# A decoder step with q, k and u projected feature-major, rotated across partition halves, and pooled by token sums on VectorE

## The chip, the cores and the metric

The program runs on the eight cores of one Trainium2 chip, the same program on each with its own data, and no data passes between the cores. The metric is device microseconds of the slowest core. The kernel before takes 2168.25 us, the median of 3 runs (2167.82 to 2479.84).

## The reference

One step of a decoder layer. The input h (normed x) is projected into u (pooling), q, k, v and three gates; q and k are rotated; the pooling branch takes a mean over a trailing window of 2, 4, 8 or 16 tokens (one width for each quarter of the channels) minus the token itself; the retention branch goes over chunks of 128 tokens with a running state R; both are merged by gates, projected, and fed to a gated feed-forward with a short convolution. Cut to what matters:

```
u_pool, q, k, v, g_ret, g_a, g_r = split(h @ w_in)
z = window_sum(u_ext, w) / min(w, pos + 1) - u          # per group of channels, w in 2, 4, 8, 16
a = z @ w_pool[g] * pool_scale
q, k = rotary(q, pos), rotary(k, pos) / sqrt(128)       # halves x1, x2: x1 cos - x2 sin, x2 cos + x1 sin
s = (q_c @ k_c.T) * dmask ;  o = s @ v_c + (q_c @ R) * xi ;  R = R * g_c + (k_c * zeta).T @ v_c
o = (o - mean) / sqrt(var + eps)                        # per token and head
m = sigmoid(g_a) * a + sigmoid(g_r) * silu(g_ret) * o ; x1 = x + rmsnorm(m @ w_out) ; ... feed-forward
```

Each core has 1026 prompt tokens (2 of context and 1024) and 128 decode tokens (16 sequences of 8, each with its own state).

## The kernel before

Everything is written by hand: each engine has a program of its own, in order, and semaphores tie them. Five stages follow one another: the state R before the core's tokens (to 145 us on the profiled core), four **pairs of heads** (the variable hp, 145 to 993 us), the output projection, the up-projection and the down-projection. The change is in the stage of the pairs alone.

A pair has a retention part and a gate part. Both follow one table, HP_STEPS, a list of steps made by hp_steps(); all engines walk through the same table in the same order, and each takes from a step what is its own. That table sets the order of the work. On TensorE (lines of the profile): step qk is 16 matmuls of a tile's 128 tokens against 512 columns of weights (L482), va and vb the two halves of v (L491, 8 matmuls each), u 16 matmuls of 256 columns (L500), R the state at the pair's start (L510). The ten token tiles are n = 0 (the decode tokens), 1 (the two context tokens) and 2 to 9. In the rest of this text **turn n** is the stretch of the table that handles tile n.

The attention steps of a tile: tr transposes the rotated q and k (L520, into the half bank 6 of PSUM); ScalarE then scales k by zeta (L814) and copies the transposes (L818). sc makes the scores (L527, the same half bank), VectorE multiplies by the mask (L1103). o makes the output (L537, L539) and, behind it, kv (L546). Then comes what this text calls the **link**: VectorE takes the statistics of o (L1044, L1047, L1050), ScalarE a root (L786), VectorE updates R (L1112), ScalarE copies R (L824), VectorE makes the scale and shift (L1057, L1059), ScalarE normalises o (L794). ot transposes it (L581). z is the pooling: matmuls of u against band matrices (L559 to L570, half bank 6 again), copied by ScalarE (L832).

Between these steps stand the samples, one decode sequence each: cast (ScalarE copies its state, L844; VectorE masks k, L1122), seq (two matmuls, L608; VectorE updates the state, L1128) and, every fourth, qR (L599). States come in and go out over SP's queue; weights come over POOL's.

VectorE rotates q and k of a tile with turn(), four operations (L978, L983, L985, L1077). PSUM is handed on by claim and release in the TensorE program: a step waits until the last user of its half bank has been read. In the gate part 48 groups of matmuls of 384 columns (L623, L637) run through four banks, and VectorE and ScalarE merge the gates.

Of the kernel before, what the change touches and what calls it, by code (L numbers as in the profile page):

```python
# [18 lines left out]
EPS = 1e-6  # L19
# [70 lines left out]

def hp_steps():
# [17 lines left out]
    for n in range(10):  # L109
        steps.append(("qk", n))  # L110
        if n >= 1:
            steps.append(("tr", n - 1))
# [6 lines left out]
        if n >= 1:  # L119
            steps.append(("sc", n - 1))  # L120
        if n >= 2:
            sample(1)
        steps.append(("u", n))
        if n == 0:
            steps.append(("R", 0))
        if n >= 1:
            steps.append(("o", n - 1) if n > 1 else ("sv", 0))
            steps.append(("z", n - 1))
        if n >= 2:
            sample(1)  # L130
        if n == 9:
            steps.append(("ot", 0))
    tail = {2: [("tr", 9)], 3: [("sc", 9)], 4: [("ot", 8), ("o", 9), ("z", 9)], 6: [("ot", 9)]}
# [15 lines left out]
HP_STEPS = hp_steps()  # L149
TA_AFTER_M = {1: 0, 3: 1, 5: 2, 6: 3, 8: 4, 9: 5, 11: 6, 12: 7, 14: 8, 15: 9}  # L150
# [20 lines left out]
def build_program():  # L171
# [10 lines left out]
    sp_in = din("sp", [4, 120, 2, 256])  # L182
# [6 lines left out]
    wu_in = din("wu", [4, 128, 4096])  # L189
# [25 lines left out]
    with es:  # L215
# [190 lines left out]
        def tensor_program(e, w):  # L406
# [67 lines left out]
            for hp in range(4):  # L474
                for step, n in HP_STEPS:
# [813 lines left out]
        def gpsimd_program(e, w):  # L1289
# [430 lines left out]
```

## Time and profile before

| | before |
|---|---|
| median of 3 runs | 2168.25 us |
| span of the profiled execution, slowest core | 2169.6 us |
| TensorE busy | 2112.5 us, 97% |
| VectorE busy | 920.9 us, 42% |
| ScalarE busy | 816.4 us, 38% |
| four retention parts, core 5 | 111.3, 112.1, 112.9, 112.2 us |
| four gate parts, core 5 | 99.8, 100.0, 99.9, 100.1 us |

The profiled execution's own time is known by its span alone; it lies 1.35 us above the median. A matmul's record is longer than the time until the next one may start, so TensorE's busy share hides short waits: how fast it streams is read from the time between starts, that is from runs of the same line in the chain of waits.

### The profile page before, as it was taken

The numbers are of one execution on the slowest core, as the hardware profiler recorded it, in microseconds if no ns is written. First come the engines' busy times: TensorE is split into PE (matmuls) and PEld (weight loads), VectorE is DVE, ScalarE is ACT, GpSimd is POOL, SyncE is SP. The second block draws the span as 40 slices with busy tenths as digits, with TensorE's granted clock in tenths as the row PEclk, the third lists the DMA queues.
The fourth block names the chain that finished last, engine by engine and source line by source line (L and its number), as shares of the span: only waits on it lengthen the run. The fifth ranks groups of instructions, "written<-read, shape, count | busy, mean of one in ns | idle before, by whom it ended". The sixth has DMA issues, their size and how long they took to land.

```text
span 2169.6 us, 33749 instructions; the slowest of 8 cores (2163.4 to 2169.6 us)
## 1 busy us (share of the span) xinstructions
PE 2112.5 (97%) x12672; PEld 1187.4 (55%) x12672; DVE 920.9 (42%) x1689; ACT 816.4 (38%) x1679; POOL 106.1 (5%) x204
## 2 busy tenths in 40 slices
PE   5999999999999999999999999999999999999998
PEld 3455566556555665554445666666666665444443
DVE  3655433543364336433555554545454543000023
ACT  2764421551155125412335555555555553000010
POOL 1000010000000000100000000000000001001000
PEclk9999999999999999999999999999999999999999
DMA  9955383437444644476756434333333436937288
GB/s 150 226 150 144 70 141 63 131 72 129 83 120 81 106 90 121 86 115 141 217 167 126 76 62 72 65 69 68 65 72 62 75 60 127 172 68 136 55 243 285
DMA packets 99740, 247.56 MB, mean 114 GB/s; under 512 B 26470, under 2 KB 62434, under 8 KB 85610
## 3 DMA queue, kind: packets, MB, share of 16 engines
q0 software_dynamic: 28800, 133.95, 36.8%
q1 hardware_dynamic: 68188, 102.01, 15.4%
q10 hardware_dynamic: 2592, 9.44, 1.2%
q8 instruction: 104, 1.70, 0.3%
q14 instruction: 56, 0.46, 0.1%
HBM read 328.68 MB, written 46.35 MB: 173 GB/s over the span
## 4 chain that ended last, share of the span: by engine, by line
PE 89%; DVE 3%; ACT 3%; issue 2%; DMA 2%; DVEq 0%; POOL 0%; SPq 0%; ACTq 0%; POOLq 0%
PE ps L697 31%; PE ps L623 17%; PE ps L713 16%; PE ps L491 6%; PE ps L676 5%; PE ps L500 3%; PE ps L482 3%; PE ps L465 2%; PE ps L440 2%; DMA arena<-wk 1%; ACT arena L794 1%; DVE arena L1044 1%; DMA arena<-arena 1%; PE ps L637 1%; DVE arena L1112 1%
## 5 line engine op out<-in xcount | busy, mean ns | idle before, releaser
L697 PE MATMUL ps<-arena 128*128 128x384 bf16 (+1 forms) x4224 | 687.9, 326 | 1.3 <-DMA arena<-arena 1.3
L697 PEld LDWEIGHTS ps<-arena 128*128 128x128 bf16 x4224 | 413.2, 98 | 275.9 <-issue 1.7
L623 PE MATMUL ps<-arena 128*128 128x384 bf16 (+1 forms) x2304 | 380.2, 326 | 0.0
L713 PE MATMUL ps<-arena 128*128 128x512 bf16 x1584 | 342.2, 379 | 0.4 <-DVE arena L1261 0.4
L623 PEld LDWEIGHTS ps<-arena 128*128 128x128 bf16 x2304 | 224.4, 98 | 147.4 <-issue 0.4
L713 PEld LDWEIGHTS ps<-arena 128*128 128x128 bf16 x1584 | 154.9, 98 | 187.4 <-issue 0.8
L1216 DVE SCALAR_TENSOR_TENSOR arena<-arena 128x1184 f32<-128x1184 f32 x88 | 127.7, 1451 | 267.7 <-ACT arena L931 259.6
L858 ACT ACTIVATE arena<-ps 128x386 f32<-128x386 f32 x144 | 70.0, 492 | 273.1 <-PE ps L623 235.4
L491 PE MATMUL ps<-arena 128*128 128x512 bf16 x640 | 149.2, 379 | 0.0
L482 PE MATMUL ps<-arena 128*128 128x512 bf16 x640 | 144.6, 379 | 0.0
L946 ACT ACTIVATE arena<-ps 128x512 bf16<-128x512 f32 x36 | 21.5, 597 | 298.7 <-PE ps L713 296.7
L1219 DVE SCALAR_TENSOR_TENSOR arena<-arena 128x1184 f32<-128x1184 f32 x88 | 127.7, 1451 | 9.5 <-DVE arena L1216 0.5
L676 PE MATMUL ps<-arena 128*128 128x512 bf16 x576 | 127.3, 385 | 0.0
L1261 DVE TENSOR_TENSOR arena<-ps,arena 128x512 f32<-128x512 f32 x27 | 18.7, 691 | 233.7 <-ACT arena L946 225.1
L482 PEld LDWEIGHTS ps<-arena 128*128 128x128 bf16 x640 | 62.0, 98 | 67.5 <-issue 0.8
L676 PEld LDWEIGHTS ps<-arena 128*128 128x128 bf16 x576 | 56.8, 99 | 69.7 <-issue 3.8
L491 PEld LDWEIGHTS ps<-arena 128*128 128x128 bf16 x640 | 60.7, 98 | 60.9
L916 ACT COPY arena<-ps 128x386 f32<-128x386 f32 x88 | 42.5, 483 | 101.1 <-PE ps L697 99.2
L500 PE MATMUL ps<-arena 128*128 128x256 bf16 x640 | 76.4, 273 | 0.9 <-ACT arena L838 0.9
L924 ACT COPY arena<-ps 128x256 f32<-128x256 f32 x88 | 32.9, 374 | 111.1 <-PE ps L697 111.1
L1235 DVE TENSOR_TENSOR arena<-arena 128x1024 bf16<-128x1024 f32 x44 | 53.9, 1225 | 43.2 <-ACT arena L895 43.2
L895 ACT ACTIVATE arena<-arena 128x1184 f32<-128x1184 f32 x44 | 52.4, 1191 | 45.8 <-DVE arena L1221 42.6
(151 smaller groups left out, 1963.6 us busy)
## 6 DMA issues: line engine op xcount, KB each, us to landing
arena<-wup POOLq DMA_DIRECT2D x44, 1024.0 KB, 8.4
arena<-wg POOLq DMA_DIRECT2D x48, 512.0 KB, 12.0
arena<-wdn POOLq DMA_DIRECT2D x44, 512.0 KB, 8.6
arena<-xall SPq DMA_DIRECT2D x17, 1024.0 KB, 10.6
arena<-sr SPq DMA_DIRECT2D x64, 256.0 KB, 3.6
nr_s<-arena SPq DMA_DIRECT2D x64, 256.0 KB, 2.2
x1d<-arena SPq DMA_DIRECT2D x9, 1024.0 KB, 4.6
arena<-x1d SPq DMA_DIRECT2D x9, 1024.0 KB, 11.8
```

What stands on the lines that cost most here:

```text
L482: ins = e.matmul(PSf(0), lhsT=hT[:, kc, ti * 128:(ti + 1) * 128], rhs=QK[:, kc, :], start=(kc == 0), stop=(kc == 15))
L491: ins = e.matmul(PSf(1), lhsT=hT[:, kc, ti * 128:(ti + 1) * 128], rhs=Vw[:, kc, :], start=(kc == 0), stop=(kc == 15))
L500: ins = e.matmul(PH(4), lhsT=hT[:, kc, ti * 128:(ti + 1) * 128], rhs=Uw[:, kc, :], start=(kc == 0), stop=(kc == 15))
L623: ins = e.matmul(ps[:, bank * 512:bank * 512 + c1 - c0], lhsT=G[i % 6][:, kc, :], rhs=hT[:, kc, 126 + c0:126 + c1], start=(kc == 0), stop= ...
L676: ins = e.matmul(ps[0:nr, (base + nb) * 512:(base + nb + 1) * 512], lhsT=mT[:, kc, c0:c1], rhs=WO[:, kc, nb * 512:(nb + 1) * 512], start=( ...
L697: ins = e.matmul(ps[:, bank * 512:bank * 512 + c1 - c0], lhsT=wb[:, kc, hf * 128:(hf + 1) * 128], rhs=h2T[:, kc, c0:c1], start=(kc == 0), ...
L713: ins = e.matmul(PSf(bank), lhsT=actT[:, kc, 128 * t:128 * t + 128], rhs=DS[down_slot(pc)][:, kc % 4, :], start=(kc == 0), stop=(kc == NJ ...
L858: e.activation(out=(sret, sgr, sga)[wh][:, c0:c1], in_=ps[:, bank * 512:bank * 512 + c1 - c0], func=AF.Sigmoid).then_inc(a_sg.h, a_sg.up(( ...
L895: e.activation(out=cv[(2 * j + 1) % 3], in_=cv[(2 * j + 1) % 3], func=AF.Gelu_apprx_tanh).then_inc(a_gl.h, a_gl.up(j))
L1216: e.scalar_tensor_tensor(out=cc, in0=uu[:, 1:1185], scalar=convtab[:, jidx, 1:2], in1=cc, op0=ALU.mult, op1=ALU.add).then_inc(v_cv.h, v_cv ...
L1219: e.scalar_tensor_tensor(out=cc, in0=uu[:, 0:1184], scalar=convtab[:, jidx, 0:1], in1=cc, op0=ALU.mult, op1=ALU.add).then_inc(v_cv.h, v_cv ...
L1235: e.tensor_tensor(out=actT[:, j, 0:1024], in0=gg[:, 0:1024], in1=vv[:, 0:1024], op=ALU.mult).then_inc(v_cv.h, v_cv.up())
```

## The change

q, k and u are no longer made token tile by token tile. The weights become the stationary operand and the tokens the moving one: step Q (f, c) makes 128 features (f = 0, 1: the two heads' q; 2, 3: k) of one of three column groups c of 384 to 512 tokens in 16 matmuls; step U (cc, c) does the same for 128 channels of u. q and k thus come out transposed, as the scores need them, and k is transposed back (step tr, 2 transposes where 4 were) for kv, now straight from PSUM through ScalarE's scaling by zeta. The rotation works across partition halves: one full multiplication by the cosine, two on 64 partitions by the sine with the halves exchanged, one addition. The band matmuls of z are gone: VectorE adds shifted token rows (window_sum: pair sums doubled hp + 1 times, then a subtraction), as steps z (cc, k) late in the retention part and early in the gate part. The groups Q and U stand partly ahead of the tiles, partly one in each turn behind sc. In a turn the table now reads va n, o n-1, tr n, ot n-2, sample, vb n, sc n, group, sample; before it read qk n, tr n-1, sample, va n, ot n-2, vb n, sc n-1, sample, u n, o n-1, z n-1, sample. Only the steps of the context tile shrink to its 2 tokens.

```diff
-    for n in range(10):
-        steps.append(("qk", n))
...
+    for f in (0, 2, 1, 3):
+        steps.append(("Q", (f, 2)))
+    steps += [("va", 0), ("vb", 0), ("tr", 0), ("R", 0), ("sc", 0)]
+    for i, (f, u) in enumerate([(0, (0, 0)), (2, (1, 0)), (1, (0, 1)), (3, (1, 1))]):
+        steps.append(("Q", (f, 0)))
+        if i == 0:
+            steps.append(("sv", 0))
+        else:
+            sample(1)
+        steps.append(("U", u))
+        sample(1)
+    between = {1: ("Q", (0, 1)), 2: ("Q", (2, 1)), 3: ("Q", (1, 1)), 4: ("Q", (3, 1)), 5: ("U", (0, 2)), 6: ("U", (1, 2))}
+    for n in range(1, 10):
+        steps.append(("va", n))
         if n >= 2:
-            sample(1)
-        steps.append(("va", n))
+            steps.append(("o", n - 1))
+        steps.append(("tr", n))
         if n >= 3:
             steps.append(("ot", n - 2))
+        sample(1)
         steps.append(("vb", n))
-        if n >= 1:
-            steps.append(("sc", n - 1))
...
+        steps.append(("sc", n))
+        if n in between:
+            steps.append(between[n])
             sample(1)
...
+        if n >= 7:
+            steps += [("z", (0, 2 * (n - 7) + k)) for k in range(2) if n < 9 or k == 0]
...
+    tail = {1: [("o", 9)], 2: [("ot", 8)] + [("z", (1, k)) for k in range(5)], 4: [("ot", 9)]}
```

TensorE, the new groups and the steps tr and sc (the claims of half banks 6 and 7 stay):

```diff
+                            ins = e.matmul(ps[:, bank * 512:bank * 512 + c1 - c0], lhsT=QK[:, kc, f * 128:(f + 1) * 128],
+                                           rhs=hT[:, kc, c0:c1], start=(kc == 0), stop=(kc == 15))
+                        ins.then_inc(p_q.h, p_q.up((hp, f, c)))
+                        release((2 * bank, 2 * bank + 1), (v_rot, (hp, f, c)))
...
-                        release((6, 7), (a_T, ("tr", hp, n)))
+                        release((6, 7), (a_kpp, (hp, n)))
                     elif step == "sc":
-                        w.wait_ge(a_T, ("tr", hp, n))
+                        c0, c1 = cols_of(ti)
+                        w.wait_ge(v_rot, (hp, 3, col_group(ti)))
                         claim(6, 7)
```

VectorE, the rotation, and one step of the sums:

```diff
+                        e.tensor_tensor(out=r1[:, 0:nn], in0=src, in1=cst[:, 0, c0:c1], op=ALU.mult).then_inc(
+                            v_rot.h, v_rot.up())
+                        e.tensor_tensor(out=r2[0:64, 0:nn], in0=src[64:128], in1=cst[64:128, 1, c0:c1],
+                                        op=ALU.mult).then_inc(v_rot.h, v_rot.up())
+                        e.tensor_tensor(out=r2[64:128, 0:nn], in0=src[0:64], in1=cst[0:64, 1, c0:c1],
+                                        op=ALU.mult).then_inc(v_rot.h, v_rot.up())
...
+                    e.tensor_tensor(out=wsum[:, lo:lo + np_], in0=src[:, lo:lo + np_], in1=src[:, lo + s:lo + s + np_],
+                                    op=ALU.add).then_inc(v_z.h, v_z.up())
```

POOL's and SP's queues: the weights of u now lie in the last two of the six gate buffers, so the loads of these two gates wait for the pair's last U group, and the loads behind them on POOL's queue (the next q and k, the next gates) with them; the band tables are no longer loaded; the mask has one buffer instead of two and is loaded behind the pair's last scores; np_u stores the last 143 tokens of u once a pair in place of two stores.

How this moves instructions. TensorE, a turn of the kernel before, from the output of the last tile to the transposes of the next (L537, L539 are o, L546 kv, L568 and L570 z, L608 a sample, L482 qk, L520 tr):

```order
L537 MATMUL ps<-arena 128x256
L539 MATMUL ps<-arena 128x256
L537 MATMUL ps<-arena 128x256
L539 MATMUL ps<-arena 128x256
L546 MATMUL ps<-arena 128x256 x2
L568 MATMUL ps<-arena 128x128
L570 MATMUL ps<-arena 128x128
L568 MATMUL ps<-arena 128x128
L570 MATMUL ps<-arena 128x128
L608 MATMUL ps<-arena 128x256 x2
L482 MATMUL ps<-arena 128x512 x16
L520 MATMUL ps<-arena 128x128 x4
```

TensorE, turn 3 of the changed kernel (L525 va and vb, L577, L579 o of the tile before, L586 kv, L558 tr, L599 ot, L626 a sample, L566 sc, L514 the group Q):

```order
L525 MATMUL ps<-arena 128x512 x8
L577 MATMUL ps<-arena 128x256
L579 MATMUL ps<-arena 128x256
L577 MATMUL ps<-arena 128x256
L579 MATMUL ps<-arena 128x256
L586 MATMUL ps<-arena 128x256 x2
L558 MATMUL ps<-arena 128x128 x2
L599 MATMUL ps<-arena 128x2 x4
L626 MATMUL ps<-arena 128x256 x2
L525 MATMUL ps<-arena 128x512 x8
L566 MATMUL ps<-arena 128x128 x2
L514 MATMUL ps<-arena 128x384 x16
```

The 16 matmuls of qk that stood between o and the next step on half bank 6 are gone from there; between o and sc now stand kv, two transposes, ot, a sample and half of v. ScalarE, the same place before (L786 root, L824 copy of R, L794 normalise, L832 copy of z, L814 zeta, L818 copy of the transposes):

```order
L786 ACTIVATE arena<-arena 128x2
L824 CAST arena<-arena 128x512
L794 ACTIVATE arena<-ps,arena 128x256 x2
L832 CAST arena<-ps 128x2x128
L844 CAST arena<-arena 128x512
L814 ACTIVATE arena<-arena 128x128 x2
L818 COPY arena<-ps 128x512
```

and in the changed kernel (L805 root, L861 copy of R, L814 normalise, L854 zeta, which now reads the transposes in half bank 6, L870 copy of ot, L876 cast, L823 copy of v):

```order
L805 ACTIVATE arena<-arena 128x2
L861 CAST arena<-arena 128x512
L814 ACTIVATE arena<-ps,arena 128x256 x2
L854 ACTIVATE arena<-ps,arena 128x128 x2
L870 COPY arena<-ps 128x4x128
L876 CAST arena<-arena 128x512
L823 CAST arena<-ps 128x512
```

The zeta pair of a tile still stands behind the normalisation of the tile before. VectorE in a turn of the changed kernel (L1181 mask, L1149 to L1157 rotation of the group, L1200 and L1206 the sample behind it, L1077 to L1084 statistics of o):

```order
L1181 TENSOR_TENSOR arena<-ps,arena 128x256
L1149 TENSOR_TENSOR arena<-ps,arena 128x384
L1151 TENSOR_TENSOR arena<-ps,arena 64x384
L1153 TENSOR_TENSOR arena<-ps,arena 64x384
L1157 TENSOR_TENSOR arena<-arena 128x384
L1200 TENSOR_SCALAR arena<-arena 128x256
L1206 SCALAR_TENSOR_TENSOR arena<-arena,ps 128x256 x2
L1077 BN_STATS arena<-ps 128x6 x2
L1080 BN_AGGR arena<-arena 128x2 x2
L1084 TENSOR_TENSOR arena<-arena 128x2
```

The rotation and a sample now stand ahead of the statistics; before, the statistics stood ahead of the rotation of the next tile.

## Rows read from the trace of the kernel before

**Rows 1.** Head of the profile's page
```profile
span 2169.6 us, 33749 instructions; the slowest of 8 cores (2163.4 to 2169.6 us)
```

**Rows 2.** Stretches: one retention part, the four's sum, one gate part (length, then busy)
```profile
356.30:468.40 112.10, 108.79 (x749) 64.80 (x749) 59.41 (x176) 48.58 (x111) 4.26 (x8) 1.00 0.49 115
...
sum 448.50, PE 435.49 PEld 259.38 DVE 238.23 ACT 193.08 POOL 19.07; mean PE 108.87 PEld 64.84 DVE 59.56 ACT 48.27 POOL 4.77
...
468.40:568.40 100.00, 99.67 (x629) 60.16 (x627) 32.05 (x53) 27.33 (x54) 6.85 (x13) 1.00 0.51 85
```

**Rows 3.** The chain of waits, in order of time: start us, us, what
```profile
307.62 23.44 PE ps L623 x144
...
365.14 3.49 PE ps L510 x32
368.63 3.45 PE ps L482 x16
...
427.13 0.22 PE ps L608 x2
427.35 1.73 PE ps L491 x8
429.07 0.22 PE ps L581 x4
...
431.79 1.75 PE ps L500 x16
```

**Rows 4.** Timeline of one link and what follows: start us, us, engine, line, [idle before]
```profile
422.05 0.27 PE L539 MATMUL ps<-arena 128*128 128x256 bf16 x1
...
422.50 0.76 DVE L1044 BATCH_NORM_STATS2 arena<-ps 128x6 f32<-128x256 f32 x2 [1.19 <-PE ps L539]
...
422.82 3.62 PE L482 MATMUL ps<-arena 128*128 128x512 bf16 x16
...
425.00 0.28 DVE L1122 TENSOR_SCALAR arena<-arena 128x256 bf16<-128x256 bf16 x1
425.20 0.74 DVE L1128 SCALAR_TENSOR_TENSOR arena<-arena,ps 128x256 f32<-128x256 f32 x2
425.32 1.02 ACT L794 ACTIVATE arena<-ps,arena 128x256 bf16<-128x256 f32 x2
...
426.23 0.37 ACT L832 CAST arena<-ps 128x256 bf16<-128x256 f32 x1
...
426.61 0.69 DVE L978 TENSOR_TENSOR arena<-ps,arena 128x512 f32<-128x512 f32 x1 [0.67 <-PE ps L482]
...
426.74 0.38 PE L520 MATMUL ps<-arena 128*128 128x128 bf16 x4 [0.31 <-ACT arena L832]
...
427.00 0.70 ACT L814 ACTIVATE arena<-arena 128x128 bf16<-128x128 bf16 x2
...
428.14 0.69 DVE L1077 TENSOR_TENSOR arena<-arena 128x512 bf16<-128x512 f32 x1 [0.17 <-DVE arena L985]
```

**Rows 5.** The same timeline, the pair's first link: the transposes behind it
```profile
392.65 0.38 PE L520 MATMUL ps<-arena 128*128 128x128 bf16 x4 [1.10 <-ACT arena L832]
```

**Rows 6.** Groups by line and shape: count | busy us, mean ns | idle before us
```profile
L1150 DVE TENSOR_TENSOR arena<-arena 128x1154 f32<-128x1154 f32 x16 | 21.8, 1361 | 70.4 <-ACT arena L858 70.1
...
L1139 DVE TENSOR_TENSOR arena<-arena,ps 128x384 f32<-128x384 f32 x32 | 17.7, 554 | 53.2 <-ACT arena L858 53.2
```

**Rows 7.** DMA issues of the page: line, count, KB each, us to landing
```profile
arena<-wg POOLq DMA_DIRECT2D x48, 512.0 KB, 12.0
```

**Rows 8.** Idle ahead of TensorE on core 5, and the stretch's granted clock (tenth figure)
```profile
1029.69 0.56 PE L648 MATMUL ps<-arena 2*128 2x2 bf16 x16 [3.17 <-DVE arena L1190]
...
1018.00:1036.00 18.00, 14.82 (x71) 6.28 (x70) 11.81 (x10) 8.37 (x12) 0.54 (x1) 0.81 0.64 175
```

**Rows 9.** The same of core 1, another place
```profile
999.70 0.39 PE L663 MATMUL ps<-arena 128*2 128x512 bf16 x4 [3.03 <-DMA arena<-wo]
...
990.00:1005.00 15.00, 11.97 (x109) 5.63 (x108) 3.03 (x4) 1.42 (x3) 1.05 (x2) 1.00 0.70 142
```

More of the change, by code:

```diff
@@ L149 @@
 HP_STEPS = hp_steps()
+GROUP_BANK = {}
+for _step, _n in HP_STEPS:
+    if _step in ("Q", "U"):
+        GROUP_BANK[_step, _n] = 2 * (len(GROUP_BANK) % 2) if len(GROUP_BANK) < 12 else 0
 TA_AFTER_M = {1: 0, 3: 1, 5: 2, 6: 3, 8: 4, 9: 5, 11: 6, 12: 7, 14: 8, 15: 9}
@@ L289, in build_program @@
         d_qk = [S("d_qk%d" % i) for i in range(2)]
+        d_u = [S("d_u%d" % i) for i in range(2)]
         d_v = [S("d_v%d" % i) for i in range(2)]
         d_g = [S("d_g%d" % i) for i in range(6)]
-        d_mask = [S("d_mask%d" % i) for i in range(2)]
+        d_mask = S("d_mask")
         d_st = [S("d_st%d" % i) for i in range(5)]
@@ L345, in build_program @@
         t2 = V("t2", 2048, F32, "p (h d) -> p h d", h=4)
+        r1, r2 = V("t1", 2048), V("t2", 2048)
+        wsum = V("t1", 4 * EW)
         tk = [V("tk%d" % i, 2048, F32, "p (h d) -> p h d", h=4) for i in range(3)]
-        mask = [V("mask%d" % i, 2048, F32, "p (a h n) -> p a h n", a=2, h=2) for i in range(2)]
-        u = [V("u", 512, BF16, boff=512 * i) for i in range(10)]
+        mask = V("mask", 2048, F32, "p (a h n) -> p a h n", a=2, h=2)
+        ext = V("ext", 4 * EW, BF16, "p (c n) -> p c n", c=2)
+        uo = V("uo", 1144, F32, "p (c n) -> p c n", c=2)
         zT = V("zT", 2 * NF * 2, BF16, "p (c n) -> p c n", c=2)
@@ L351, in build_program @@
         Rbf = V("Rbf", 1024, BF16, "p (h v) -> p h v", h=2)
[L352 to L353 removed]
+        qT = V("qT", 4 * NF, BF16, "p (h n) -> p h n", h=2)
+        kT = V("kT", 5120, BF16, "p (h n) -> p h n", h=2)
         vb = [V("v%d" % i, 1024, BF16) for i in range(2)]
@@ L1454, in sync_program @@
                         load_state(hp, s + 4)
-                w.wait_ge(v_uo, (hp, 9))
-                e.dma_start(out=np_p[:, hp * 256:(hp + 1) * 256], in_=uo[113:128, :]).then_inc(
-                    d_np.h, d_np.up((hp, 9), 16))
+                w.wait_ge(a_u, (hp, 1, 2))
+                e.dma_start(out=np_u[hp], in_=uo.rearrange("p c n -> p (c n)")).then_inc(d_np.h, d_np.up(hp, 16))
+                if hp < 3:
+                    w.wait_ge(v_st, ("S", hp, 9))
+                    e.dma_start(out=mask, in_=mask_in[hp + 1].rearrange("p (a h n) -> p a h n", a=2, h=2)).then_inc(
+                        d_mask.h, d_mask.up(hp + 1, 16))
                 w.wait_ge(v_st, ("R", hp, 9))
@@ L1660 @@
     convtab = np.concatenate([cw, cb_], axis=0).transpose(2, 1, 0).reshape(128, 352)
-    tab = np.ascontiguousarray(np.concatenate(
-        [col16(g_pre_mix), col16(g_pre_ffn), col16(gn_gain), col16(pool_scale), consts, convtab], axis=1))
+    tabs = [np.ascontiguousarray(np.concatenate(
+        [col16(g_pre_mix), col16(g_pre_ffn), col16(gn_gain), col16(pool_scale), consts, convtab, epsc,
+         _ratios(half * 1024)], axis=1)) for half in range(2)]
     gvec = np.stack([A_(g_post_mix), A_(g_post_ffn), A_(g_pre_ffn)], axis=0)
@@ L1667 @@
     in_maps = []
-    band_cache = {}
     for c in cores:
@@ L1711 @@
         y_sample[16 * c:16 * c + 16] = r["y_s"].reshape(16, 8, D)
-        nps[16 * c:16 * c + 16] = r["np_s"]
+        new = r["np_u"].reshape(4, 128, 2, 143).transpose(3, 0, 2, 1).reshape(143, 1024)
+        nps[16 * c:16 * c + 16, 0:7] = r["np_h"]
+        nps[16 * c:16 * c + 16, 7:15] = new[15:].reshape(16, 8, 1024)
         nrs[16 * c:16 * c + 16] = r["nr_s"]
@@ L1715 @@
         if half == 1:
-            npp[b] = r["np_p"]
+            npp[b] = new[:15]
             nrp[b] = r["nr_p"]
```

443 lines of the change are left out of this document (230 added, 213 removed), and 3 rows, old and new, of the table o.

## The prediction

> **What bounds the kernel now.** The head of the page gives the span [rows 1]; the page's busy shares call TensorE full, but its records overlap, so I read the stretches and then the chain of waits. A retention part takes 112.10 us, the four together 448.50 us, a gate part 100.0 us [rows 2]. From the chain, 16 matmuls of 512 columns stream in 3.45 us, 16 of 256 in 1.75, the 32 of R in 3.49, half of v in 1.73, a sample's two or kv's two in 0.22, four transposes in 0.22, and 144 matmuls of a gate's 384 columns in 23.44, that is 0.163 each [rows 3]. The gate part is 576 of these (93.8 us), 24 for pooling (3.9) and some 2 us of tails: TensorE streams there without a hole. In the retention part the stream is 10 x (3.45 + 3.45 + 1.75) = 86.5, R 3.5, and the small steps: transposes 3.8, scores 1.0, o and kv 5.2, z 2.0, samples 3.5, qR 1.3, sv 0.2, together 107.0. So about 5 us per pair are waits. The timeline shows where: the last matmul of o starts at 422.05, the statistics at 422.50, the normalisation ends at 426.34, the copy of z behind it at 426.60, and the transposes, which need that half bank, start at 426.74 [rows 4]. They wait 0.31 us by the records, 0.47 against the stream; the pair's first link waits 1.10 [rows 5], since ScalarE loads the root's function table there. So TensorE is the bound, and the link is already 0.5 us longer than the work laid over it.
>
> **The change, part by part.**
>
> TensorE's stream shrinks. Q moves 2 x 1154 + 2 x 1280 columns where qk moved 10 x 512 (per 16 matmuls): 33.0 us for 34.5. U: 15.9 for 17.5. The second half of the transposes goes (1.1), z (2.0, and 0.2 in the gate part), tr and sc of the last tile move from the gate part into the retention part. That is 101 us for 107, and 0.55 less in each gate part: 6.5 us per pair, 26 in all, if nothing waits.
>
> The turn is where it is decided. Before, z and the 3.45 us of qk lay over the link. Now, as the order rows show, between o of tile n-1 and sc of tile n stand kv 0.22, tr 0.11, ot 0.22, a sample 0.22 and half of v 1.73: 2.5 us [rows 3]. And sc claims the half bank that tr filled, which is free when ScalarE has done the zeta pair, and that stands in ScalarE's program behind the root, the copy of R and the normalisation of tile n-1. From the last start of o the link takes 426.34 - 422.05 = 4.29 us, the zeta pair 0.70, the hand-over 0.14 (426.60 to 426.74) [rows 4]: 5.1 us over 2.6 (2.5 and the last matmul's own 0.11). The zeta pair now reads PSUM: no row has it, its bounds are 0.37 (one z copy of as many elements) and 1.02 (the normalisation pair, twice the width); I take 0.70, the same width and count. Waiting behind sc on TensorE: the group, va and so the next o; the loop closes on itself.
>
> The period, from sc's start T. TensorE: sc 0.11, group 2.61, sample 0.22, va 1.73, o's last start 0.33 later: T + 5.0; statistics could start 0.45 later (422.05 to 422.50), T + 5.45. VectorE has first to rotate the group: that starts 0.17 us after the group's modelled end (422.82 + 3.62 to 426.61), T + 3.05, and takes 2.22 (426.61 to 428.83, as many elements in four operations as now), then the sample 0.94 (425.00 to 425.94) [rows 4]: free at T + 6.25. From there 3.84 (422.50 to 426.34), 0.70 and 0.14: the next sc at T + 10.9. TensorE has 7.6 us of work in it; it waits 0.7 us at the middle sample, which needs VectorE's update, and 2.6 at sc. So turns 2 to 5, which follow Q groups, take 10.9 each. Turns 6 and 7 follow U groups, whose three copies lie on ScalarE in time: 10.4 (a qR in it) and 9.9. Turns 8 and 9 follow no group: o's last start is T + 2.2, the link's end T + 7.3, with 2.75 us of waiting. Their z steps stand ahead of the statistics on VectorE. One sum over 1026 tokens is bounded below by 1.2 (1361 ns for 1154 elements and 554 for 384 make 1.05 ns an element [rows 6]) and with the decode tokens' sum is 1.5. Pair 0 has one sum, pairs 1 to 3 up to four: two of them ahead of turn 8 put it at 8.7, the same in pair 3 ahead of turn 9. Turns 2 to 9: 78.5, 79.9, 79.9, 81.3, and 0.8 for the root's table in three pairs (1.10 less 0.31 [rows 4, 5]): 322 us in all.
>
> The head, up to sc of turn 1: twelve groups, v and R, 45.9 us of stream. VectorE has 2.22 us for a group of 2.61, and 2.22 to 2.8 plus two samples of 0.94 for a Q and U together of 5.3 to 6.2: it fits, with about 2 us where a second sample waits for the first's update. With ot and sc 48.1, or 193 in four pairs. The retention parts then take 515 for 448.5: **+66**.
>
> The gate part loses 0.55 and gains a little: z (1, k) stands on VectorE between the gate results, 3.4 us (pair 0) to 8 (pair 3), and the third gate's bank waits for it: 0, 0, 1.6 and 3.1 us, and 0.6 each for ot of the last tile behind a table load. **+3**.
>
> Costed at nothing: on POOL's queue the loads of gates 4 and 5 now wait for the last U group, and q and k of the next pair behind them; they land in 12.0 us [rows 7], and gate 4 is first used 12 groups (31 us) into the gate part. Uncovered they would cost those 12 us a pair. On SP's queue the mask is loaded a whole gate part ahead of its use, np_u's store has nothing behind it that a turn waits for, and the larger table of the rotation is loaded in the first stage, ahead of all pairs. ScalarE loses ten copies of transposes, ten of z; none is in the link, and z's copy, which was, is replaced by the longer zeta pair.
>
> TensorE's clock. At 1029.69 TensorE on core 5 had been idle 3.17 us, and the stretch around it has a granted clock of 0.81: part of it ran at the 1.2 GHz level, and (1 - 0.81) x 18 = 3.4 us were lost [rows 8]. On core 1 an idle of 3.03 left 1.00, the full 2.4 GHz [rows 9]. The new waits are 2.6 us, 24 in turns 2 to 7 and eight in turns 8 and 9, some of those longer. Bounds: nothing, or 3.4 us for each of 24: 82. I take a sixth of that, 14.
>
> Sum against the profiled execution: 2169.6 + 66 + 3 + 14 = 2253; the median lies 1.35 below the span, so **2251 us**.
>
> VectorE's sine operations use inputs and outputs on different halves. In the rows an operation follows the last by less than its own duration (0.69 long, the next 0.61 after it, as the four together show: 2.22 for 1536 elements). The Trainium skill (VectorE: DVE Perf Modes, "Two Vector instructions with no wait between them") holds an operation until all earlier ones are done when its start quadrant differs from the last one's. No row here shows such an operation. By that rule a rotation would take about 0.2 us more, 0.2 x 16 in the turns, and the sum would be 2254.
>
> **The rivals.**
>
> *The stream decides (not slower).* If ScalarE and VectorE got tile n-1 out of the way within 2.6 us of o, TensorE would stream: 2169.6 - 26, less some 14 of the old waits: 2130 to 2143. For it: the work between the turns is less than before. Against: the link's 4.29 us is made of operations that the change leaves as they are, and the order leaves zeta behind it. It decides from a link of 1.8 us.
>
> *The link is shorter than I read by 1.3 us a turn* (VectorE's rotation and sample done ahead of o, and a quick zeta from PSUM): 32 x 1.3 = 42 less, 2210, within 2%.
>
> *The half-width operations are slow.* If each costs twice its 0.55 us, a rotation takes 1.1 more: 18 us in the 16 turns, and in the head VectorE falls behind the groups by about 3 us a pair: 2281. For it: no row has an operation across partitions. Against: the rows' durations go by elements per partition.
>
> *The clock falls in every wait*: 2239 + 82 = 2320.
>
> **How the numbers follow.** The loop in the turn as worked out, 0.74, with its own range 2225 to 2285; the shorter link 0.08; the stream 0.06; slow half-width operations 0.06; the clock in every wait 0.06. The likeliest gives 2251. From 2205 to 2295 the range holds the first, the second and the fourth, and leaves out the stream and the clock. About 2% (43 us) is what a measurement of this kernel can tell from no change: slower by more than that is 0.86 (0.74, 0.06 and 0.06), within it 0.12, faster 0.02.
>
> **What would show it.** In the changed kernel's profile: retention parts of 127 to 131 us and gate parts of 99 to 103; TensorE waiting 2 to 3 us at sc for ScalarE's zeta pair, eight times a pair; starts of sc 10 to 11 us apart in turns 2 to 7 and 7 to 9 in the last two; a rotation of 2.2 us ending after o; a few short stretches of clock below 1.00. The prediction is wrong if sc waits for less than 1 us, if TensorE waits longest in the head, or if the parts differ from pair to pair by more than the z steps.

## The result, and the profile after

| | before | after |
|---|---|---|
| median | 2168.74 us (4 runs) | 2265.09 us (4 runs) |
| ratio, 95% interval | | 1.044 (1.0426 to 1.0454) |
| span of the profiled execution | 2169.6 us | 2261.5 us |
| four retention parts, core 5 | 448.50 us | 534.70 us |
| four gate parts, core 5 | 399.8 us | 409.10 us |
| granted clock, core 5 | 0.995 | 0.984 |

The median of the kernel before now holds a fourth run; one run of each kernel was slower, with one die at a lower clock, and the ratio leaves it out.

The changed kernel is slower by 4.4%, 14 us above the 2251 forecast and inside its range of 2205 to 2295. All lines below are the changed kernel's unless said otherwise: L514 the group Q, L538 the group U, L525 v, L577 and L579 o, L566 sc, L626 a sample, L641 a gate, L854 ScalarE's zeta pair.

The head of the page, which answers to [rows 1], and two of its costliest groups (count, busy us, mean ns, then the idle time just before them and its releaser):

```profile
span 2261.5 us, 32878 instructions; the slowest of 8 cores (2249.2 to 2261.5 us)
...
L641 PE MATMUL ps<-arena 128*128 128x384 bf16 (+1 forms) x2304 | 383.4, 328 | 6.3 <-DVE arena L1217 6.3
...
L566 PE MATMUL ps<-arena 128*128 128x128 bf16 (+1 forms) x80 | 11.0, 220 | 78.1 <-ACT arena L854 78.1
```

TensorE waits 78.1 us ahead of sc, all of it for ScalarE's zeta pair. The gates wait 6.3 us for VectorE. The stretches that answer to [rows 2], first a retention part and the sum of the four, then three gate parts and the sum of the four (length, busy time of PE, PEld, DVE, ACT and POOL, granted clock, DMA share, GB/s):

```profile
376.90:510.90 134.00, 110.75 (x669) 60.06 (x667) 70.52 (x195) 41.56 (x100) 2.91 (x6) 0.95 0.38 94
...
sum 534.70, PE 440.00 PEld 239.78 DVE 285.34 ACT 165.40 POOL 15.07; mean PE 110.00 PEld 59.95 DVE 71.33 ACT 41.35 POOL 3.77
```

```profile
277.20:376.90 99.70, 98.93 (x618) 59.53 (x614) 35.00 (x51) 24.54 (x47) 7.85 (x15) 1.00 0.51 86
510.90:612.70 101.80, 100.80 (x617) 60.05 (x615) 36.60 (x53) 24.53 (x46) 7.90 (x15) 0.98 0.49 85
...
981.50:1087.00 105.50, 100.88 (x621) 60.07 (x618) 40.02 (x57) 24.53 (x46) 9.36 (x18) 0.98 0.50 88
sum 409.10, PE 399.68 PEld 239.11 DVE 149.71 ACT 98.08 POOL 33.00; mean PE 99.92 PEld 59.78 DVE 37.43 ACT 24.52 POOL 8.25
```

The retention parts are 86.2 us longer, the gate parts 9.3, and the other stages 3.6 shorter: together the 91.9 of the span. The second pair cut at the starts of sc, that is turns 3, 4, 5, 7, 8 and 9 (same columns):

```profile
437.18:449.32 12.14, 9.29 (x51) 4.93 (x52) 6.48 (x20) 3.76 (x11) 0.00 (x0) 0.88 0.29 89
449.32:461.86 12.54, 10.07 (x59) 5.23 (x59) 6.47 (x20) 3.84 (x10) 0.00 (x0) 0.86 0.29 85
461.86:472.91 11.05, 8.10 (x50) 4.45 (x51) 6.58 (x20) 4.25 (x11) 0.00 (x0) 1.00 0.23 72
...
484.87:494.66 9.79, 7.33 (x46) 4.05 (x47) 2.95 (x13) 5.06 (x15) 2.11 (x4) 1.00 0.51 103
494.66:503.46 8.80, 6.40 (x31) 3.00 (x32) 5.38 (x14) 3.23 (x9) 0.00 (x0) 0.81 1.02 147
503.46:510.57 7.11, 4.71 (x31) 2.53 (x32) 2.58 (x10) 3.22 (x9) 0.00 (x0) 1.00 0.81 168
```

Where the granted clock was 1.00 a turn with a Q group takes 11.05 us, one with a U group 9.79, one without a group 7.11. Where it was 0.86 or 0.88 the same kind of turn takes 12.1 to 12.5. The timeline of turn 5, from sc to sc, which answers to [rows 4] (start us, us, engine, line, what, idle before):

```profile
461.86 0.27 PE L566 MATMUL ps<-arena 128*128 128x128 bf16 x2 [2.16 <-ACT arena L854]
461.98 2.76 PE L514 MATMUL ps<-arena 128*128 128x384 bf16 x16
...
464.92 0.56 DVE L1149 TENSOR_TENSOR arena<-ps,arena 128x384 f32<-128x384 f32 x1 [2.26 <-PE ps L514]
...
466.76 0.56 DVE L1157 TENSOR_TENSOR arena<-arena 128x384 bf16<-128x384 f32 x1
466.85 0.27 PE L579 MATMUL ps<-arena 128*128 128x256 bf16 x1
...
467.43 0.74 DVE L1206 SCALAR_TENSOR_TENSOR arena<-arena,ps 128x256 f32<-128x256 f32 x2
...
468.09 0.75 DVE L1077 BATCH_NORM_STATS2 arena<-ps 128x6 f32<-128x256 f32 x2
468.32 0.38 PE L626 MATMUL ps<-arena 128*128 128x256 bf16 x2 [0.35 <-DVE arena L1206]
...
471.24 1.01 ACT L814 ACTIVATE arena<-ps,arena 128x256 bf16<-128x256 f32 x2
472.15 0.62 ACT L854 ACTIVATE arena<-ps,arena 128x128 bf16<-128x128 bf16 x2
...
472.91 0.27 PE L566 MATMUL ps<-arena 128*128 128x128 bf16 x2 [2.49 <-ACT arena L854]
```

With T = 461.86 the last matmul of o starts at T + 4.99 and the statistics at T + 6.23, behind rotation and sample. The normalisation ends 4.16 after that, the zeta pair takes 0.62, and sc starts 0.14 later.

### The profile page after: what moved, and what is told of

The parts are those of the page before. It is cut to its first block, busy times and chain, and to the rows that moved or that the text cites. A ratio compares the mean times of both kernels' runs of the same rounds, so it can differ in the third digit from the quotient of the medians.

```text
span 2261.5 us, 32878 instructions; the slowest of 8 cores (2249.2 to 2261.5 us)
## 1 busy us (share of the span) xinstructions
PE 2118.0 (94%) x12304; PEld 1166.5 (52%) x12304; DVE 990.1 (44%) x1777; ACT 777.2 (34%) x1599; POOL 104.6 (5%) x200
## 4 chain that ended last, share of the span: by engine, by line
PE 84%; DVE 6%; ACT 3%; issue 3%; DMA 2%; DVEq 0%; POOL 0%; ACTq 0%; SPq 0%; POOLq 0%
PE ps L715 30%; PE ps L731 15%; PE ps L641 15%; PE ps L514 6%; PE ps L694 6%; PE ps L525 4%; PE ps L494 2%; PE ps L469 2%; PE ps L538 2%; DMA arena<-xall 1%; DVE arena L1077 1%; ACT arena L814 1%; DVE arena L1190 1%; ACT arena L854 1%; DVE arena L1206 1%
## 5 line engine op out<-in xcount | busy, mean ns | idle before, releaser
L715 PE MATMUL ps<-arena 128*128 128x384 bf16 (+1 forms) x4224 | 687.9, 326 | 1.3 <-DMA arena<-arena 1.3
L715 PEld LDWEIGHTS ps<-arena 128*128 128x128 bf16 x4224 | 413.2, 98 | 275.9 <-issue 1.7
L641 PE MATMUL ps<-arena 128*128 128x384 bf16 (+1 forms) x2304 | 383.4, 328 | 6.3 <-DVE arena L1217 6.3
L731 PE MATMUL ps<-arena 128*128 128x512 bf16 x1584 | 342.2, 379 | 0.4 <-DVE arena L1339 0.4
L641 PEld LDWEIGHTS ps<-arena 128*128 128x128 bf16 x2304 | 225.7, 98 | 156.7 <-issue 10.5
L731 PEld LDWEIGHTS ps<-arena 128*128 128x128 bf16 x1584 | 154.9, 98 | 187.4 <-issue 0.8
L525 PE MATMUL ps<-arena 128*128 128x512 bf16 x640 | 157.5, 392 | 0.1
L514 PE MATMUL ps<-arena 128*128 128x384 bf16 (+2 forms) x768 | 148.9, 352 | 2.4 <-DVE arena L1157 2.0
L694 PE MATMUL ps<-arena 128*128 128x512 bf16 x576 | 126.4, 383 | 0.0
L514 PEld LDWEIGHTS ps<-arena 128*128 128x128 bf16 x768 | 76.2, 102 | 63.6 <-issue 16.1
L525 PEld LDWEIGHTS ps<-arena 128*128 128x128 bf16 x640 | 62.9, 100 | 64.3 <-issue 7.8
L694 PEld LDWEIGHTS ps<-arena 128*128 128x128 bf16 x576 | 56.6, 99 | 69.0 <-issue 2.4
L566 PE MATMUL ps<-arena 128*128 128x128 bf16 (+1 forms) x80 | 11.0, 220 | 78.1 <-ACT arena L854 78.1
L538 PE MATMUL ps<-arena 128*128 128x384 bf16 (+1 forms) x384 | 70.4, 339 | 0.0
## 6 DMA issues: line engine op xcount, KB each, us to landing
arena<-x1d SPq DMA_DIRECT2D x9, 1024.0 KB, 10.1
```

The lines of the kernel that those rows point to most:

```text
L514: ins = e.matmul(ps[:, bank * 512:bank * 512 + c1 - c0], lhsT=QK[:, kc, f * 128:(f + 1) * 128], rhs=hT[:, kc, c0:c1], start=(kc == 0), sto ...
L525: ins = e.matmul(PSf(bank), lhsT=hT[:, kc, ti * 128:(ti + 1) * 128], rhs=Vw[:, kc, :], start=(kc == 0), stop=(kc == 15))
L538: ins = e.matmul(ps[:, bank * 512:bank * 512 + c1 - c0], lhsT=Uw[:, kc, cc * 128:(cc + 1) * 128], rhs=hT[:, kc, c0:c1], start=(kc == 0), s ...
L641: ins = e.matmul(ps[:, bank * 512:bank * 512 + c1 - c0], lhsT=G[i % 6][:, kc, :], rhs=hT[:, kc, 126 + c0:126 + c1], start=(kc == 0), stop= ...
L694: ins = e.matmul(ps[0:nr, (base + nb) * 512:(base + nb + 1) * 512], lhsT=mT[:, kc, c0:c1], rhs=WO[:, kc, nb * 512:(nb + 1) * 512], start=( ...
L715: ins = e.matmul(ps[:, bank * 512:bank * 512 + c1 - c0], lhsT=wb[:, kc, hf * 128:(hf + 1) * 128], rhs=h2T[:, kc, c0:c1], start=(kc == 0), ...
```

## The experiments

Times are medians; each ratio is to the kernel before, run on the same chip.

**ScalarE takes the zeta pair ahead of the link.** One engine's program is reordered, nothing else:

```diff
+ACT_STEPS = list(HP_STEPS)
+for _n in range(2, 10):
+    ACT_STEPS.remove(("tr", _n))
+    ACT_STEPS.insert(ACT_STEPS.index(("o", _n - 1)), ("tr", _n))
...
-                for step, n in HP_STEPS:
+                for step, n in ACT_STEPS:
```

> The changed kernel with one edit on ScalarE alone: in its own program the zeta pair of tile n stands ahead of the root, the copy of R and the normalisation of tile n-1, no longer behind them. TensorE's and VectorE's programs stay as they are. Theory (the wait at sc is the zeta pair behind the link, 20.7 us a pair on core 5): TensorE no longer waits at sc, the granted clock stays up in the turns, and the time falls by 4 x 20.7 = 83 us and some 20 of lost clock, less a few us that come back in the last two turns, where the mask stands on VectorE behind the statistics and the z sums: 2155 to 2185. Rival A (VectorE is the late one: rotation and sample stand ahead of the statistics, so the mask is late and o waits in place of sc): half or less of it, 2205 to 2240, with TensorE waiting 1 to 2 us at o in every turn. Rival B (the clock falls whatever TensorE waits for): about 2182 with a granted clock still near 0.985.

Measured: 2181.28 us, 1.0066 (1.005 to 1.0082), 84 us below the changed kernel by the medians, 81 by the ratios, and inside the theory's 2155 to 2185. Groups of TensorE in this kernel (its core 4; L570 is sc, L529 v, L581 o, L630 a sample):

```profile
L570 PE MATMUL ps<-arena 128*128 128x128 bf16 (+1 forms) x80 | 10.7, 214 | 0.0
...
L529 PE MATMUL ps<-arena 128*128 128x512 bf16 x604 | 147.1, 386 | 13.4 <-ACT arena L827 11.5
...
L581 PE MATMUL ps<-arena 128*128 128x256 bf16 (+1 forms) x72 | 18.3, 280 | 10.5 <-ACT arena L827 10.1
...
L630 PE MATMUL ps<-arena 128*128 128x256 bf16 x128 | 24.5, 272 | 11.6 <-DVE arena L1210 11.2
```

The 78.1 us at sc are gone with VectorE's program unchanged, so they came from the place of the zeta pair in ScalarE's program and not from a late mask of VectorE: rival A falls. The time is the one that rival B named, but with a clock of 0.993 to 0.994 on all cores and not 0.985, so it falls too: the clock came back, and other waits took its place. Some 22 us of new waits stand at v and o. Both wait for L827, ScalarE's copy of v, which now is what stands behind the link; the expectation had only a few us there, behind the mask.

**The group ahead of sc.** In turns 1 to 6 the group moves back over the link, where qk was:

```diff
         steps.append(("vb", n))
-        steps.append(("sc", n))
         if n in between:
             steps.append(between[n])
+        steps.append(("sc", n))
+        if n in between:
             sample(1)
```

> The changed kernel with the group of turns 1 to 6 moved ahead of sc, so that its 2.6 us lie over the link, as those of qk did before. Theory: sc no longer waits in turns 2 to 6 (5.2 us of work over a link and zeta pair of 5.1), but the mask now stands on VectorE behind the rotation of that group, so o waits about 1 us in the four turns with a Q group: 1.1 to 2.2 us a turn gained in 5 turns of 4 pairs, and most of the clock drops of these turns gone: 2195 to 2225. Turns 7 to 9 keep their 2.2 to 2.7 us. Rival (VectorE's rotation paces the turn whatever the order): the turns keep 10.9 us and the time stays at 2255 to 2270.

Measured: 2224.44 us, 1.0261 (1.0244 to 1.0277). The groups for sc, o and v in this kernel:

```profile
L567 PE MATMUL ps<-arena 128*128 128x128 bf16 (+1 forms) x80 | 10.7, 215 | 31.4 <-ACT arena L855 31.4
```

```profile
L578 PE MATMUL ps<-arena 128*128 128x256 bf16 (+1 forms) x72 | 19.0, 288 | 12.1 <-DVE arena L1201 12.1
```

```profile
L526 PE MATMUL ps<-arena 128*128 128x512 bf16 x640 | 157.2, 391 | 13.2 <-ACT arena L824 13.2
```

As expected: 2.6 us of matmuls over the link take the wait at sc from 78.1 to 31.4 (only turns 7 to 9 still wait there), and 12.1 come back at o. The records name the operation right behind the mask on VectorE (L1201). The mask itself stands between the group's rotation and L1201 in VectorE's program, so o waits for the mask, and the mask for the rotation. Another 13.2 come back at v, which the expectation did not have: v waits for ScalarE's copy of v (L824), the wait that the first experiment shows too.

**More work in the waits.** In turns 2 to 9 the first half of v is streamed twice, the first pass thrown away (step vf), the second where TensorE waited:

```diff
-        steps.append(("va", n))
+        steps.append(("vf" if n >= 2 else "va", n))
...
         sample(1)
+        if n >= 2:
+            steps.append(("va", n))
         steps.append(("vb", n))
...
```

> The changed kernel with more work: in turns 2 to 9 the first half of v is streamed twice (8 matmuls of 512 columns, 1.73 us; the first pass is thrown away), the second time between the sample and the second half, where TensorE otherwise waits for the zeta pair. 32 x 1.73 = 55 us more of stream, laid into waits of 2.2 to 2.8 us. Theory (the waits at sc cost their own time and, on top, the clock that falls behind them): sc starts as late as before, TensorE idles 0.4 to 1.1 us ahead of it, the granted clock stays at 1.00 in the turns, and the kernel with more work is the faster one by 15 to 25 us: 2240 to 2250. Rival A (the clock level does not hang on these waits): 2263 to 2270 with a granted clock near 0.985. Rival B (the wait is not at zeta, so the added stream lengthens each turn): up to 2320.

Measured: 2243.82 us, 1.0352 (1.033 to 1.0374): with 55 us more of stream it is 21 us faster than the changed kernel by the medians, 19 by the ratios ((1.044 - 1.0352) x 2168). Its group for sc, and on its core 5 87 us of the second pair and the sum of the four retention parts; then the corresponding stretch of the changed kernel (columns as above, the granted clock is the third figure from the end):

```profile
L568 PE MATMUL ps<-arena 128*128 128x128 bf16 (+1 forms) x80 | 10.6, 212 | 24.3 <-ACT arena L856 24.3
```

```profile
423.00:510.00 87.00, 78.59 (x494) 42.50 (x493) 46.09 (x147) 38.20 (x88) 3.17 (x6) 1.00 0.42 93
...
sum 515.40, PE 474.29 PEld 257.99 DVE 285.32 ACT 165.19 POOL 15.04; mean PE 118.57 PEld 64.50 DVE 71.33 ACT 41.30 POOL 3.76
```

```profile
421.50:511.50 90.00, 68.77 (x408) 36.03 (x409) 44.18 (x144) 35.01 (x87) 2.11 (x4) 0.92 0.43 101
```

The wait at sc shrinks by 53.8 us, as much as was laid in, so the turns are no longer and no shorter by it. What changed is the clock: 1.00 where it was 0.92. The mean of core 5 rises from 0.984 to 0.993, worth 36.2 - 15.7 = 20.5 us ((1 - clock) x span in each), and that is the whole gain. The waits at sc thus cost their 78 us of idle time and about 21 more in clock.

**The sums z (1, k) one gate group later.**

```diff
-    tail = {1: [("o", 9)], 2: [("ot", 8)] + [("z", (1, k)) for k in range(5)], 4: [("ot", 9)]}
+    tail = {1: [("o", 9)], 2: [("ot", 8)], 3: [("z", (1, k)) for k in range(5)], 4: [("ot", 9)]}
```

> The changed kernel with VectorE's sums z (1, k) moved one gate group later: behind the third result of the first gate instead of between its second and third. Theory (the third gate's bank waits for VectorE, which has the sums of up to 8 us ahead of its multiplication): the gate parts of pairs 2 to 4, 101.8, 102.1 and 105.5 us on core 5, fall to 99.3 to 100, with the drop of the clock behind the longest wait: 6 to 10 us in all, 2255 to 2260. Rival (the extra length of the gate parts comes from the tail of the retention part, ot and o of the last tile, or from late weights): 2263 to 2267.

Measured: 2252.2 us, 1.0393 (1.0377 to 1.041): 13 us gained by the medians, 10 by the ratios ((1.044 - 1.0393) x 2168), where 6 to 10 were expected. The gate group of its core 5, and the sum of its four gate parts:

```profile
L641 PE MATMUL ps<-arena 128*128 128x384 bf16 (+1 forms) x2304 | 379.6, 326 | 0.0
```

```profile
sum 399.00, PE 395.91 PEld 238.24 DVE 149.78 ACT 98.11 POOL 33.05; mean PE 98.98 PEld 59.56 DVE 37.44 ACT 24.53 POOL 8.26
```

The 6.3 us of waits are gone, and the gate parts are 10.1 us shorter, the clock's share included. The rival falls: the tail of the retention part is where it was, and all four gate parts now take 99.7 to 99.8 us.

**The copy of v ahead of the normalisation.** ScalarE's program of the first experiment, with one step more moved:

```diff
-    ACT_STEPS.insert(ACT_STEPS.index(("o", _n - 1)), ("tr", _n))
+    _i = ACT_STEPS.index(("o", _n - 1))
+    ACT_STEPS.remove(("vb", _n))
+    ACT_STEPS[_i:_i + 1] = [("tr", _n), ("o", _n - 1), ("vb", _n), ("on", _n - 1)]
...
```

Here vb is the copy of v, and the new step on is the normalisation, taken out of step o.

> The kernel of e1_zeta_first (2181 us) with one more edit on ScalarE: the copy of v of tile n stands ahead of the normalisation of tile n-1, right behind the copy of R. Theory (what is left in the turns of e1 is the copy of v behind the link: in pair 2 on core 5 the next tile's v waits 0.2 to 0.5 us in three turns and 2.14 in one, and o waits 0.70 and 1.37 in the last two): these waits go, with the one drop of the clock behind the longest, 5 to 7 us a pair: 2153 to 2163. Rival (VectorE's mask, behind the link there, is what is late): o and v wait as before, 2176 to 2184.

Measured: 2168.04 us, 1.0005 (0.9995 to 1.0015): 13 us gained where 18 to 28 were expected. The groups for v, a sample and o in this kernel:

```profile
L532 PE MATMUL ps<-arena 128*128 128x512 bf16 x640 | 150.1, 379 | 0.0
...
L633 PE MATMUL ps<-arena 128*128 128x256 bf16 x128 | 24.4, 272 | 13.9 <-DVE arena L1214 13.9
L584 PE MATMUL ps<-arena 128*128 128x256 bf16 (+1 forms) x72 | 17.6, 272 | 6.9 <-ACT arena L821 6.9
```

The wait at v is gone, so its cause is shown. Of the 10.5 at o 6.9 are left under another name: o now waits for L821, the normalisation, which was pushed behind the copy and frees o's half banks. The samples wait 2.3 us more. My expectation had counted both as gained.

**The rotation without the exchange of halves.**

```diff
-  r2[0:64, 0:nn], in0=src[64:128], in1=cst[64:128, 1, c0:c1]
+  r2[0:64, 0:nn], in0=src[0:64], in1=cst[0:64, 1, c0:c1]
-  r2[64:128, 0:nn], in0=src[0:64], in1=cst[0:64, 1, c0:c1]
+  r2[64:128, 0:nn], in0=src[64:128], in1=cst[64:128, 1, c0:c1]
```

> The changed kernel with the two sine operations of the rotation kept within their half of the partitions (first half to first half, second to second): q and k are then rotated wrongly, in the same number of operations and elements. In the changed kernel the four operations of a group of 384 columns start 0.59, 0.59 and 0.65 us apart, each only when the one ahead has ended, and a rotation takes 2.39 us. Theory A (it is the change of partition half between one operation and the next that holds them): the first sine operation, which now begins on the same partitions as the cosine ahead of it, starts 0.48 to 0.52 after it, the second, which begins on the other half, still 0.59 after the first; a rotation takes about 2.3. Theory B (an operation on 64 partitions, or one out of PSUM, has these distances by itself): all distances stay. The time stays within 5 us of 2265 either way. By the Trainium skill (VectorE: DVE Perf Modes, 'Two Vector instructions with no wait between them') theory A holds, since an operation waits there for all earlier ones when its start quadrant is another than that of the one before.

Measured: 2260.13 us (one run). A rotation of the changed kernel, then one of this kernel:

```profile
454.20 0.56 DVE L1149 TENSOR_TENSOR arena<-ps,arena 128x384 f32<-128x384 f32 x1 [4.07 <-PE ps L514]
454.79 0.56 DVE L1151 TENSOR_TENSOR arena<-ps,arena 64x384 f32<-64x384 f32 x1
455.38 0.55 DVE L1153 TENSOR_TENSOR arena<-ps,arena 64x384 f32<-64x384 f32 x1
456.03 0.56 DVE L1157 TENSOR_TENSOR arena<-arena 128x384 bf16<-128x384 f32 x1
```

```profile
451.46 0.56 DVE L1149 TENSOR_TENSOR arena<-ps,arena 128x384 f32<-128x384 f32 x1 [4.09 <-PE ps L514]
451.94 0.54 DVE L1151 TENSOR_TENSOR arena<-ps,arena 64x384 f32<-64x384 f32 x1
452.51 0.56 DVE L1153 TENSOR_TENSOR arena<-ps,arena 64x384 f32<-64x384 f32 x1
453.17 0.56 DVE L1157 TENSOR_TENSOR arena<-arena 128x384 bf16<-128x384 f32 x1
```

Only the first sine operation starts earlier, 0.48 after the cosine where it was 0.59. The second, which changes the half, still starts 0.03 after the first has ended, as before. A rotation takes 2.27 where it took 2.39, and by the medians on core 5 the first distance shrinks by 0.11 to 0.12 in the rotations of all column groups. Theory A holds. An operation on 64 partitions lasts as long as one on 128 (0.56 us).

**Without the waits.** The kernel of the fifth experiment, with the middle sample behind the second half of v and z (1, k) as in the fourth:

```diff
-        sample(1)
         steps.append(("vb", n))
+        sample(1)
```

> The kernel of e5_vcopy_early with two edits more: the middle sample of each turn stands behind the second half of v instead of ahead of it, and VectorE's sums z (1, k) stand behind the first gate's third result, as in e4_z_behind (which gained 13 us). Theory (with the waits gone the smaller stream decides, as the rival 'the stream decides' had it): 12 to 13 us from the gate parts and 0.3 to 0.7 us in five turns of each pair, 6 to 14 us in all: 2130 to 2143, faster than the kernel before by 1 to 2%. Rival (VectorE, with 7.2 us of work in a turn of 7.6 to 8, paces the turns now): 2144 to 2155, no faster than the kernel before by more than 1%.

Measured: 2152.55 us, 0.993 (0.9917 to 0.9944). This lies in the rival's range, but by the records for another reason than the rival's: o still waits 6.9 us for ScalarE's normalisation and qR 3.9 for a cast, while the samples wait 7.1 for VectorE, down from 13.9, most of it in the head:

```profile
L633 PE MATMUL ps<-arena 128*128 128x256 bf16 x128 | 24.6, 273 | 7.1 <-DVE arena L1214 7.1
L584 PE MATMUL ps<-arena 128*128 128x256 bf16 (+1 forms) x72 | 17.6, 272 | 6.9 <-ACT arena L821 6.9
...
L624 PE MATMUL ps<-arena 128*32 128x256 bf16 x128 | 6.4, 277 | 3.9 <-ACT arena L884 3.9
```

**The head's samples ahead of the rotation.** VectorE's program alone:

```diff
+VEC_STEPS = list(HP_STEPS)
+for _f in (2, 1, 3):
+    _i = VEC_STEPS.index(("Q", (_f, 0)))
...
+    VEC_STEPS[_i:_j] = VEC_STEPS[_i + 1:_j] + VEC_STEPS[_i:_i + 1]
```

> The kernel of e7_no_waits with one edit on VectorE alone: in the head, the sample that follows a Q group is taken ahead of that group's rotation. Theory (in the head TensorE waits 0.93 and 1.01 us at two samples a pair, and 0.46 ahead of a group, because the update of the sample ahead stands behind a rotation of 2.4 to 2.8 us): 1.5 to 2.4 us a pair go, 6 to 10 us below e7_no_waits. Rival (the rotation then ends too late for the bank that the next but one group wants): no more than 2 us below e7_no_waits.

Measured: 2148.39 us, 0.9914 (0.9901 to 0.9926), the fastest version found, 0.9% below the kernel before. The groups of Q and of a sample in this kernel, and the sum of its retention parts (core 5):

```profile
L528 PE MATMUL ps<-arena 128*128 128x384 bf16 (+2 forms) x768 | 138.2, 335 | 5.2 <-DVE arena L1172 4.8
...
L640 PE MATMUL ps<-arena 128*128 128x256 bf16 x128 | 24.6, 274 | 0.3 <-DVE arena L1221 0.3
```

```profile
sum 428.40, PE 411.56 PEld 233.35 DVE 280.70 ACT 159.51 POOL 15.04; mean PE 102.89 PEld 58.34 DVE 70.17 ACT 39.88 POOL 3.76
```

The samples' wait falls from 7.1 to 0.3, but Q waits 5.2 where it waited 2.4 in the version ahead, since the later rotation frees its bank later: 4 us gained of the 6 to 10 expected, so both theories had a part.

**Another bank for o of tile 8, and an earlier cast.**

```diff
+def o_half(n):
+    return 8 if n == 8 else 10
...
-                        claim(10, 11)
+                        ob = o_half(n)
+                        claim(ob, ob + 1)
...
+ACT_STEPS.remove(("cast", 15))
+ACT_STEPS.insert(ACT_STEPS.index(("on", 4)), ("cast", 15))
```

> The kernel of e8_no_waits_head (2148 us) with two edits more: the output o of tile 8 goes to the half banks 8 and 9, which the samples no longer need by then, instead of 10 and 11; and on ScalarE the last state's cast stands ahead of a normalisation and a copy of transposes, not behind them. Theory (what is left there in each pair is o waiting 0.60 and 1.02 us in turns 8 and 9 for the normalisation of the tile before, which frees its half banks, and 1.24 us at a qR for that cast): o of tile 8 and qR no longer wait, 2 to 3.2 us a pair, 8 to 13 us in all: 2135 to 2141. Rival (the chain from o over statistics, root and mask to the next o is itself as long as a turn without a group, so that the next wait on it takes the place): o waits as long for the mask, only qR's 1.2 us a pair are gained, 2143 to 2146.

Measured: 2152.86 us, 0.993 (0.9915 to 0.9946): neither theory, and by the medians 4 us slower than the version ahead, though the intervals overlap. The wait at qR is gone and that at o halved, from 6.9 to 3.6, but the transposes of o (L620) wait 12.9 where they waited 4.2, 8.3 of it for the normalisation (L835). Their group, and the transposes at the end of a retention part on core 5:

```profile
L620 PE MATMUL ps<-arena 128*128 128x128 bf16 (+1 forms) x160 | 15.1, 215 | 12.9 <-ACT arena L835 8.3 <-ACT arena L892 4.5
...
456.33 0.38 PE L620 MATMUL ps<-arena 128*128 128x128 bf16 x4 [1.73 <-ACT arena L835]
```

All of the 8.3 falls on these transposes, once a pair: they are those of the decode tile (step ot 0), which the table puts behind the last sc and the program puts into half banks 8 and 9. These were free of samples by then, but o of tile 8 now lies in them until its normalisation has read it. So the run shows that the waits at qR and in part at o can be removed, and that the half banks chosen were not free; it says nothing against a bank that is.

## Why the prediction was right, and where its sizes were off

- **The bound moved to the place that was named.** sc waits for the zeta pair behind the link, 78.1 us by the records, eight waits a pair of 2.0 to 3.8 us on core 5, and moving that pair alone takes 84 us off.
- **The period of a turn** came out close to what was worked out. Statistics at T + 6.23 (T + 6.25 forecast), a Q turn 11.05 (10.9; 10.59 to 11.17 over the four pairs), a U turn without qR 9.79 (9.9), all at clock 1.00. Three of its terms missed by little: the zeta pair took 0.62, not 0.70, the rotation 2.40 (464.92 to 466.76 + 0.56), not 2.22, and the stretch from the statistics to the end of the normalisation 4.16, not 3.84. The T + 6.23 agrees by luck: the forecast's own terms add up to T + 6.21, and the longer rotation was made up by the sample behind it, which held the statistics for 0.77 us and not 0.94. The turn without a group took 7.11 (7.3), and turn 8 with the sums of z ahead of the statistics 8.26 and 8.54 in the third and fourth pair (8.7).
- **The held operations** were set aside in favour of the row. By the rule in the Trainium skill (VectorE: DVE Perf Modes, "Two Vector instructions with no wait between them") a rotation was to take an estimated 0.2 us more. The trace agrees, with 0.18 (2.40 for 2.22), and the run without the exchange shows the hold itself, 0.12 of 2.39 for the one that it takes away. The row that the forecast took in its place had no such operation.
- **The head** took 425.51 - 376.90 = 48.6 us (48.1 forecast).
- **The retention parts** were to be 127 to 131 us and are 133.3 to 134.0 on core 5. The step that failed is the clock's term. The "sixth" of the upper bound, 14 us, was a choice that no row backed, and it was mis-sized: core 5 lost 36.2 us by its mean clock where it had lost 10.8 before, 25 more, and the run with filled waits puts 21 of them on the waits at sc. That run's retention parts take 127.9 to 130.3 us, together 515.4: the 515 of the forecast, which had the clock in a term of its own. The bounds (0 and 82) held; 25 is nearly a third of the upper one, where a sixth was taken from two idles of similar length that ended differently [rows 8, 9]. The "few short stretches" of lower clock were in four of the eight turns 2 to 9 of that pair at 0.81 to 0.88.
- **The gate parts** were to grow by 3 us and grew by 9.3 on core 5, 99.7 to 105.5 for the 99 to 103 forecast. The third gate's bank waits for VectorE's sums, as forecast, but 6.3 us on the whole for 4.7. Part of two gate parts ran below the full clock (0.98), about 1.7 us lost in each, which the gate term did not hold: in the second pair behind the last wait at sc, in the fourth behind a wait of 3.85 us for the sums.
- **The 14 us** between forecast and median are 8.9 in the span (6.2 too little in the retention parts, 6.3 in the gate parts, less 3.6 that the other stages gave unforecast) and 4.9 because the median lies 3.6 above the profiled span, where the forecast put it 1.35 below. That the misses did not add up to more is in part luck.
- **Costed at nothing:** the gates have no idle that a DMA ended, and the loads of the gates' weights land in 5.7 us [rows 7: 12.0]. That held.
- **The rivals.** The stream decides only once the order of ScalarE is changed, and then not wholly: the retention parts of the best version take 107.1 us, the time 2148 and not 2130 to 2143. About 20 us of waits are left in its records (6.9 at o, 5.2 at Q, 4.2 at ot, 3.9 at qR), enough for what is missing, but no run takes them away without others. Of the shorter link nothing showed but a zeta pair 0.08 us quicker. Half-width operations last no longer than full ones. The clock did not fall in every wait, but in more than the forecast assumed.

## What to carry to other kernels

When an edit takes work off the engine that is the bound, look in the program of the other engines for what used to lie under that work. Here 78 us of waits came from one pair of operations that an engine, which works in the order of its program, did behind a longer chain that the pair had no need of, and one reordering on that engine took them away. Price a wait of a few microseconds on TensorE with the clock that may fall behind it, here about a quarter on top, and judge a removed wait only after asking what the same engine now does later: five of the seven reorderings gave part or all of their gain back at another step, one of them because the bank it moved to had another user.

## What was not expected of the hardware

A kernel that streamed 55 us more was 21 us faster. After an idle of 2.17 us the group of Q at 449.58 took 4.28 us to the next start (453.86), where the same 16 matmuls take 2.60 at full speed (461.98 to 464.58); the granted clock of the stretch from 449.32 to 454.07 was 0.64, so part of it ran at the 1.2 GHz level:

```profile
449.32:454.07 4.75, 4.75 (x20) 2.48 (x21) 0.43 (x1) 1.43 (x3) 0.00 (x0) 0.64 0.37 108
```

After an idle of 2.16 at 461.86 the clock was 1.00 (461.86 to 472.91, shown above). So idles of the same length ended in either level, in the same pair. On core 5, 14 of the 32 turns 2 to 9 of the four pairs have a granted clock of 0.80 to 0.88, the others 0.98 to 1.00.
